# Token-major K by eight DMA transposes a layer instead of by TensorE

### Which function is being tuned?

```python
qh, kh, vh = heads(q), heads(k) * (HEAD_DIM ** -0.5), heads(v)
...
s = jnp.einsum('bthd,bshd->btsh', qc, kc) * w_intra
...
C_new = decay[..., None, None] * C + jnp.einsum('bsh,bshd,bshe->bhde', w_state, kc, vc)
n_new = decay[..., None] * n + jnp.einsum('bsh,bshd->bhd', w_state, kc)
```

### What does the change do?

`k_by_tokens`, its PSUM tiles, its semaphore and the eight copies a layer that emptied the tiles (four on VectorE, four on ScalarE) go. SyncE issues eight DMA transposes a layer in their place: for each half of the tokens and each head, one that reads `kf_fm` (128 dimensions x 512 tokens) and writes four blocks of `k_tm` (128 tokens x 4 tiles x 128 dimensions), each once its tile of `kf_fm` has been copied from PSUM. Ahead of the scan TensorE waits for the last of them instead of for the last two copies.

```diff
@@ signals
+        kt_ld = sig("kt_ld", per=8, step=16)
...
@@ tensor engine
-            def k_by_tokens(l, tiles):
-                for t in tiles:
-                    ps = tile(("kt", l, t), ev(l, "kt", t))
-                    for n in range(4):
-                        q.wait_ge(ev(l, "kf", t // 4 * 4 + n))
-                    for hd in range(4):
-                        m = mm(ps[:, hd * 128:(hd + 1) * 128], kf_fm[:, hd, tok(t)], ident_bf[:])
-                    m.then_inc(p_kt.sem, 1)
...
                 proj_fm(l, "q", ("q", l), p_q, range(4, 8))
-                k_by_tokens(l, range(4))
                 ps = tile(("cum", l), d_gp.at(l, 3))
...
                 mm(ps[:, 0:128], G_tm[:].rearrange("p t g -> p (t g)"), ident[:]).then_inc(p_tr.sem, 1)
-                k_by_tokens(l, range(4, 8))
...
                 proj_tm(l, "xp", ("xp", l), p_xp, None, range(8))
-                q.wait_ge(ev(l, "kt", 6))
-                q.wait_ge(ev(l, "kt", 7))
+                q.wait_ge(kt_ld.at(l, 7))
                 q.wait_ge(d_p0.at(l, 15))
@@ scalar engine
-                copies(l, "kt", p_kt, tm(k_tm), (1, 3))
                 copies(l, "v", p_v, tm(v_tm), (5, 7))
-                copies(l, "kt", p_kt, tm(k_tm), (5, 7))
@@ vector engine
-                copies(l, "kt", p_kt, tm(k_tm), (0, 2))
...
-                copies(l, "kt", p_kt, tm(k_tm), (4, 6))
@@ sync engine
                     state_in(0, dr, cin[dr][:], cin_ld[dr])
+                for h in range(2):
+                    for hd in range(4):
+                        q.wait_ge(ev(l, "kf", h * 4 + hd))
+                        s_.dma_start_transpose(out=k_tm[:, h * 4:h * 4 + 4, hd * 128:hd * 128 + 128], in_=kf_fm[:, hd, half(h)]).then_inc(kt_ld.sem, 16)
                 q.wait_ge(a_ssq.at(l, 7))
```

More of the change, by code:

```diff
@@ L289, in sig @@
             return Sig(nc, ctx, name, per, head, step)
[L292 to L295, removed]
+        D_EV = [("kf", 0), ("kf", 2), ("q", 0), ("q", 2), ("v", 0), ("v", 2), ("kf", 4), ("kf", 6), ("q", 4), ("q", 6),
+                ("v", 4), ("v", 6)] + [(st, i) for st in ("xp", "su", "yc") for i in range(0, 8, 2)]
+        A_EV = [("kf", 1), ("kf", 3), ("q", 1), ("q", 3), ("v", 1), ("v", 3), ("kf", 5), ("kf", 7), ("q", 5), ("q", 7),
+                ("v", 5), ("v", 7)]
         A_EV += [("xp", i) for i in (1, 3, 5, 7)]
@@ L316, in build_program @@
         p_sq = sig("p_sq", per=4)
-        p_xp, p_su, p_sv, p_q, p_kf, p_kt, p_v = (sig(n, per=8) for n in ("p_xp", "p_su", "p_sv", "p_q", "p_kf", "p_kt", "p_v"))
+        p_xp, p_su, p_sv, p_q, p_kf, p_v = (sig(n, per=8) for n in ("p_xp", "p_su", "p_sv", "p_q", "p_kf", "p_v"))
         p_g, p_cum, p_tr = (sig(n, per=1) for n in ("p_g", "p_cum", "p_tr"))
@@ L508, in build_program @@
                 assign_unit(l, "q", i)
-            for i in range(4):
-                assign_unit(l, "kt", i)
             assign(("cum", l))
@@ L514, in build_program @@
             assign(("tr", l))
-            for i in range(4, 8):
-                assign_unit(l, "kt", i)
             for t in range(NT):
```

### Where does the old version spend its time?

How to read it: one execution, slowest core, us unless ns; L and a number is a source line. 1 busy time by engine, 2 the same in 40 slices (tenths; PEclk the granted TensorE clock), 3 DMA queues, 4 the chain that set the end, 5 groups by cost and what they waited for, 6 DMA issues and landing times.

```text
span 2150.8 us, 33541 instructions; the slowest of 8 cores (2143.1 to 2150.8 us)
## 1 busy us (share of the span) xinstructions
PE 2060.3 (96%) x11022; PEld 1003.4 (47%) x11230; DVE 1193.0 (55%) x2393; ACT 754.4 (35%) x1511; POOL 220.1 (10%) x420
## 2 busy tenths in 40 slices
PE   3999999999999999999999999999999999999998
PEld 2554444444454544444445544444445544444445
DVE  2387766662458785654337867565344877552112
ACT  3344425420245432531043542443023443253102
POOL 1001110111001000111100100011200100000100
PEclk6999999999999999999999999999999999999999
DMA  9638795899536655599924855579953575545612
GB/s 183 124 109 159 123 172 88 137 159 168 91 60 147 110 92 86 85 169 157 154 39 109 158 86 90 80 120 162 166 96 69 125 131 79 78 74 75 106 22 79
DMA packets 75944, 243.04 MB, mean 113 GB/s; under 512 B 10240, under 2 KB 11776, under 8 KB 75776
## 3 DMA queue, kind: packets, MB, share of 16 engines
q0 software_dynamic: 59904, 213.02, 61.2%
q1 hardware_dynamic: 15872, 27.85, 4.5%
HBM read 422.31 MB, written 12.65 MB: 202 GB/s over the span
## 4 chain that ended last, share of the span: by engine, by line
PE 82%; DVE 7%; issue 5%; DMA 3%; ACT 2%; DVEq 0%; POOL 0%; SPq 0%; ACTq 0%; POOLq 0%
PE psum L639 82%; DVE s_C L1225 2%; DMA s_arena<-x 1%; DVE s_ftiles L1225 1%; DMA s_wslot<-w_ada 1%; DMA s_wslot<-w_in 1%; ACT s_arena L974 0%; ACT s_u_fm L974 0%; DVE s_C L1228 0%; ACT L974 0%; DVE s_arena L1232 0%; DVE s_arena L1228 0%; DVEq L93 0%; DVE s_vw_ext L1225 0%; ACT s_ftiles L974 0%
## 5 line engine op out<-in xcount | busy, mean ns | idle before, releaser
L639 PE MATMUL psum<-s_u_fm,s_wslot 128*128 128x512 bf16 x4249 | 975.7, 380 | 22.7 <-DMA s_wslot<-w_in 8.9
L639 PEld LDWEIGHTS psum<-s_u_fm,s_wslot 128*128 128x128 bf16 x4352 | 420.4, 98 | 507.9 <-issue 32.1
L639 PE MATMUL psum<-s_arena,s_wslot 128*128 128x512 bf16 x2002 | 476.8, 379 | 3.5 <-DVE s_arena L1232 1.1
L639 PEld LDWEIGHTS psum<-s_arena,s_wslot 128*128 128x128 bf16 x2048 | 200.4, 98 | 242.9 <-issue 3.5
L974 ACT ACTIVATE s_ftiles<-psum 128x512 f32<-128x512 f32 x224 | 133.7, 597 | 376.6 <-PE psum L639 376.5
L1228 DVE SCALAR_TENSOR_TENSOR s_x_fm<-psum,s_modfm,s_x_fm 128x512 f32<-128x512 f32 x128 | 95.6, 750 | 295.9 <-PE psum L639 295.9
L974 ACT ACTIVATE s_tmpb<-psum 128x512 bf16<-128x512 f32 x256 | 151.7, 596 | 252.5 <-PE psum L639 247.1
L639 PE MATMUL psum<-s_wslot,s_u_fm 128*128 128x512 bf16 x994 | 229.1, 379 | 1.6
L1266 DVE SCALAR_TENSOR_TENSOR s_wslot<-s_wslot,s_crep 128x1024 bf16<-128x1024 bf16 x144 | 173.1, 1219 | 25.7 <-DMA s_wslot<-w_adaT 25.6
L974 ACT ACTIVATE s_ftiles<-s_x_fm 128x512 bf16<-128x512 f32 x108 | 63.5, 621 | 297.4 <-DVE s_x_fm L1228 297.4
L974 ACT ACTIVATE s_arena<-psum 128x512 bf16<-128x512 f32 x144 | 83.7, 593 | 197.1 <-PE psum L639 196.8
(11 more groups left out here) (150 smaller groups left out, 1709.5 us busy)
## 6 DMA issues: line engine op xcount, KB each, us to landing
s_wslot<-w_in POOLq DMA_DIRECT2D x104, 512.0 KB, 9.7
s_wslot<-w_ff POOLq DMA_DIRECT2D x104, 512.0 KB, 8.3
s_wslot<-w_adaT POOLq DMA_DIRECT2D x72, 512.0 KB, 11.0
s_wslot<-poolm POOLq DMA_DIRECT2D x36, 512.0 KB, 6.1
s_wslot<-w_ada POOLq DMA_DIRECT2D x24, 512.0 KB, 15.4
s_wslot<-w_branch POOLq DMA_DIRECT2D x24, 512.0 KB, 8.9
s_arena<-w_ff POOLq DMA_DIRECT2D x24, 512.0 KB, 18.6
c_out<-s_Cout SPq DMA_DIRECT2D x32, 258.0 KB, 8.9
```

The costliest lines, as they stand in the source:

```text
L639: return t_.matmul(out, lhsT=lhsT, rhs=rhs, start=start, stop=stop)
```

### How long did it take before?

| | before |
|---|---|
| median of 3 runs | 2151.75 us |
| profiled execution, its own time | 2152.36 us |
| span of the profiled core (core 4) | 2150.8 us |
| spans of the eight cores | 2143.1 to 2150.8 us |
| TensorE matmul busy | 2060.3 us (96%) |
| VectorE busy | 1193.0 us (55%) |
| ScalarE busy | 754.4 us (35%) |
| mean granted TensorE clock | 0.990 |
| moved by DMA | 243.04 MB |

### What did the forecast say?

The prediction took TensorE to bound the kernel everywhere the change acts. From 2151.75 us it took 8.5 us for the matmuls and added 1 us for later weight loads, giving about 2144 us, range 2136 to 2158 us.

### What happened to the run time?

The kernel needs nearly the same time, 0.45% less.

The kernel after takes 2141.99 us in the median, against 2151.75 us before. The ratio is 0.9955 with a 95% interval of 0.9939 to 0.997, so the gain is 9.8 us, with 6.5 to 13.1 us as its bounds. The predicted 2144 us lies 2 us above the measured time.

The account below looks back on a forecast made before the run.

Parts of the forecast that it names:

- The stage is bound by TensorE, so only its own instructions count: Wherever the change acts, TensorE is busy 96% of the span; only what leaves its own sequence shortens the run.
- The matmuls' price, 8.5 us: TensorE's 128 transposing matmuls: 1.06 us per batch of 16, two batches a layer, four layers, 8.5 us saved in all.
- Nothing for the copies that VectorE and ScalarE lose: The 32 PSUM copies removed, eight a layer, sit on engines busy for 55% and 35%; no gain was counted.
- The DMA transposes are done long before they are read: Ahead of the scan: 1 MB a layer takes about 19 us, with some 67 us for all eight pieces, 46 for four.
- 1 us for weight loads that come later: Weight loads coming later were predicted to add 1 us to the whole time.
- The way to a slower kernel, transposes at 12 us each, one after the other: Eight take 96 us, the scan starts 29 us late in each layer, about 2259 us; slower by over 2%: chance 0.09.
- The sum: Whole kernel: 2151.75 - 8.5 + 1 = about 2144 us; within 2% had a chance of 0.90.

### Why was the prediction right?

The main cause of the gain is that 128 transposing matmuls left TensorE's own sequence. Put back alone, with the DMA transposes still running and the 32 copies still gone, they brought the time back to 2153.47 us (1.0012 of before, 0.9991 to 1.0033) and the stretch from the first gating matmul to the first product with `s_Cd_bf`, just behind the start of the scan, back from 48.1 to 49.9 us in layer 1, and from 193.4 to 200.7 us over the four layers. Before the change these were 49.9 and 200.8 us.

**The stage is bound by TensorE, so only its own instructions count.** Right for the kernels before and after: in layer 1 TensorE has no wait in the stretch in either. It shrank by 1.7 to 2.1 us in each layer, against 1.8 us for two batches of 16 matmuls.

**The matmuls' price, 8.5 us.** Right in mechanism, too large by 1.3 us. I took the busy time of a batch, 1.06 us; but its last matmul is still listed as running when the next instruction starts, 0.90 us after the batch's own start. Eight times 0.90 is 7.2 us, and 7.4 us is what the stretches lost. The Trainium skill, "TensorE: Matmul & The Clock Gate", section "Wait — 56ns, not 53.3ns?", gives 55.6 ns from start to start for warm matmuls of 128 columns. The trace agrees: 0.90 us over 16 is 56 ns, while a single one is listed with 219 ns.

**Nothing for the copies that VectorE and ScalarE lose.** This step missed, though it cost the forecast nothing. The average shares of 55% and 35% said that these engines have room; the stage says otherwise. With three quarters of the matmuls gone and all copies kept, 1.36 us of matmuls went in a layer but the stretch fell only from 49.9 to 49.1 us, because TensorE then waited for VectorE's masking of the scores. Leaving out VectorE's two K copies ahead of that masking took the wait away (48.6 us); leaving out two of ScalarE's did not (49.2 us). So with the matmuls thinned out their full price was had only once VectorE's copies went too, and 2.3 us over the four layers hung on it. The full change takes these copies along; what would be lost with all the matmuls gone and the copies kept was not run.

**The DMA transposes are done long before they are read.** Right. Allowed were 67 us for eight; on core 4 in layer 1 they were issued within 22 us, and the last had landed at 619.1 us where the reader came at 656.79 us. On every core and in every layer the last landed at least 29.6 us ahead of its reader. With them issued some 13 us ahead of the reader instead, the stretches lost at most 0.8 us in the median and 1.8 us on one core. The Trainium skill, "Advanced Engine Details and Errata", section "X-Bar Transpose (TRN2)", says that such transposes run as fast as regular DMAs, at 350 to 400 GB/s. This case does not bear that out for eight pieces of 128 KB: with the eight issued in a row, 1 MB (1.05 million bytes) took 12.1 us of issuing, which is 87 GB/s. The measurement decides, and the window was wide enough for either.

**1 us for weight loads that come later.** No run shows it. With the transposes of layers 1 to 3 left out, the four stretches were the same to the tenth, and the time was no lower: 2145.48 us, 0.9973 of before (0.9953 to 0.9993), against 0.9955 (0.9939 to 0.997) with them.

**The way to a slower kernel, transposes at 12 us each, one after the other.** It did not come about: a transpose landed 3.8 us after its issue in the median of layer 1 on core 4 (4.5 us over all 32 of the slowest core; the longest of all, in layer 0 on core 6, took 22.9 us), and when all eight were issued in 12 us, with a median landing of 4.6 us, they overlapped instead of taking 8 x 4.6 = 37 us.

**The sum.** Forecast were -8.5 + 1 = -7.5 us, measured -9.8 us in the medians and -10.1 us in the mean of the eight profiled cores (2147.2 to 2137.1 us). Of the latter the stretches hold 7.4 us and 2.7 us lie elsewhere. So that 2144 us came within 2 us of the time is in part luck: the matmuls were priced 1.1 us above what the stretches lost, the 1 us for weight loads was not there, and the 2.7 us were not in the sum.

Of these, 0.4 us in layer 1 and 0.3 us in layer 2 went behind the scan (398.9 to 398.5 us and 399.0 to 398.7 us from its end to the next gating). This part goes with the copies: in layer 1 it stood at 398.5 us in every kernel without the 32 copies, with the matmuls put back and with no transposes in that layer too, and at 398.8 us in the three kernels with a quarter of the matmuls, which kept at least six of a layer's eight copies. In layer 2 VectorE's copies of K tiles 4 and 6 account for it (398.7 us without these two, 399.0 us without two of ScalarE's); in layer 1 they alone do not, and which ones do is not shown.

Another 1.2 us lie in layer 0 behind the scan (406.0 to 404.8 us in the mean of the cores), where the granted clock differs: four of the eight cores before have a further 3.4 us at half clock some 245 to 295 us after their first matmul, and none after. The four cores before that have no such dip took 404.5 us in the mean, no longer than the 404.8 us after, so the dips hold all of it. The last 0.7 us or so are spread over the rest of the run, and no run here explains them. On core 4 before the dip is seen in stretches of 3 us (columns: stretch, its length, busy us of TensorE, weight loads, VectorE, ScalarE and GpSimd, then granted clock, DMA share, GB/s):

```profile
300.00:303.00 3.00, 2.71 (x8) 1.07 (x10) 0.00 (x0) 0.00 (x0) 0.26 (x1) 0.60 1.02 174
303.00:306.00 3.00, 3.00 (x13) 1.30 (x12) 1.21 (x2) 0.60 (x1) 0.00 (x0) 0.83 1.09 178
306.00:309.00 3.00, 3.00 (x16) 1.37 (x14) 1.56 (x3) 0.62 (x2) 0.00 (x0) 1.00 1.01 172
```

The row of 300 to 303 us holds 8 matmuls instead of 16. Just ahead, from 295 to 300 us, TensorE had been busy for 3.67 of 5 us; but core 0 after, busy for 3.69 of the same 5 us, had no dip there. Such dips also stood on three cores of the kernel with the matmuls put back, on four of the one with a quarter of the matmuls, on three of the one with transposes in layer 0 alone, and on one of the one whose transposes are issued late. I count these 1.2 us as scatter, but with one profiled execution of each kernel it is not ruled out that the change makes such dips rarer.

### What carries over to other kernels?

Price matmuls that leave a full TensorE by the distance from their start to the start of the next instruction, not by their busy time, and measure the gain between two landmarks on the same core: here that resolved 0.1 us where the whole time resolved 3 us. When work leaves the bounding engine, look at what the engine behind it does in the same few us, since its average share does not show that it becomes the next limit. The DMA transposes were free here because their reader came about 30 us or more after the last had landed; count their issue time in the queue, here 12 us for eight in a row, where less time is left.

### What did the runs show of the hardware?

A DMA transpose of 128x512 bf16 from SBUF to SBUF held SyncE's queue for 1.2 us in the median (1226 ns in layer 1 on core 4 and 2237 ns at the most, in layer 0 up to 13.1 us on core 7). Plain loads of a 258 KB state held it for less, two of them for 0.81 to 1.74 us, as here on core 0 after. The prediction had no term for issuing.

```profile
641.99 0.81 SPq L1707 DMA_DIRECT2D s_ftiles<-cinit  x2
649.11 1.74 SPq L1707 DMA_DIRECT2D s_cin<-cinit  x2
```

The 32 transposes added 33280 - 15872 = 17408 packets to the hardware queue, 544 each, of 241 bytes in the mean (4.20 MB over them), and yet TensorE waited for the projections' weights no longer: 8.9 us on the slowest core before and 8.3 us on the slowest core after.

```profile
q1 hardware_dynamic: 15872, 27.85, 4.5%
```

That is the hardware queue before (packets, MB, share of 16 engines); the row of after stands in the page above, with 5.9%.
